# First x tile loaded ahead of the constants, and part of the key setup moved into the first key slots

### What is the reference?

```python
y = rms_norm(x, norm_g[0, 0])                 # x: 2048 x 1024
xx = shift_right(y, 1) - y
xk = y + xx * mu[2]
k = xk @ w_rkv[1]                             # 1024 x 1024
w = -softplus(-(w0 + tanh(xw @ w1) @ w2)) - 0.5   # w1: 1024 x 64, w2: 64 x 1024
a = sigmoid(a0 + (xa @ a1) @ a2)              # a1: 1024 x 64, a2: 64 x 1024
kk = k * k_k; kk = kk / norm_per_head(kk)
k = k * (1 + (a - 1) * k_a)
...                                           # recurrence, output projection, conv FFN
```

### What does the change do?

The DMA of tile 0 of x is issued before the small DMAs of the constants instead of after them (panels 0 and 1 stay after them). On ScalarE the list ahead of slot 0 interleaves panels 0 to 3 with the two halves of tile 0's split; panels 4 to 7 go to slots 0 to 3, wa2 to slot 4, the squares of tile 1 to slot 1 and its root to slot 2. VectorE's low parts of panels 4 to 7 go to slots 0 to 3, the mean and reciprocal of tile 1 to slots 1 and 2. Tile 0's shift is made in two halves, the second after the first half of the blend; TensorE's first 12 matmuls wait for the first half's low part alone.

```diff
 def fill_constants(...):   # sync engine
+                first_loads(sp)
                 ...        # the constants' ten DMAs
-                first_loads(sp)
+                more_loads(sp)
 # ScalarE
                 scale_x(0)
-                for p in range(4):
-                    high_panel(p)
+                high_panel(0)
+                high_panel(1)
                 high(0, 0)
+                high_panel(2)
                 high(0, 1)
-                for p in range(4, KC):
-                    high_panel(p)
-                act.wait_ge(wa2_loaded, 32)
-                nc.scalar.activation(wa2[:, HI, :], wa2_raw[:, :], ACT.Copy).then_inc(wa2_hi, 1)
-                square_x(1)
-                root_x(1)
+                high_panel(3)
+                def high_wa2():
+                    act.wait_ge(wa2_loaded, 32)
+                    nc.scalar.activation(wa2[:, HI, :], wa2_raw[:, :], ACT.Copy).then_inc(wa2_hi, 1)
 # ScalarE's slot
                         tt, p = keys_of
+                        if n == 1:
+                            square_x(1)
+                        if n == 2:
+                            root_x(1)
                         if p == 2:
                             take_hidden(tt)
+                        if n < 4:
+                            high_panel(4 + n)
+                        if n == 4:
+                            high_wa2()
                         take_k(tt, p)
 # VectorE
+                def shift_first(half):
+                    if half == 0:
+                        dve.wait_ge(carried, CREDIT + 1)
+                        dve.wait_ge(yt_ready, CREDIT + 2 * TB)
+                    qs = slice(4 * half, 4 * half + 4)
+                    V.tensor_tensor(raw[:, qs, :], yT[0][:, qs, 0:T], yT[0][:, qs, 1:T + 1], ALU.subtract).then_inc(first_shifted, 1)
                 take_y(0)
-                shift(0)
+                shift_first(0)
                 blend(0, 0)
+                shift_first(1)
+                low_first(0)
                 low_panel(0)
-                low_first(0)
                 blend(0, 1)
                 low_first(1)
                 for p in range(1, 4):
                     low_panel(p)
-                for p in range(4, KC):
+                def low_late_panel(p):
                     dve.wait_ge(wk_hi, p + 1)
                     V.tensor_tensor(...)
-                mean_x(1)
-                invert_root(1)
 # VectorE's slot
+                    if n == 1:
+                        mean_x(1)
+                    if n == 2:
+                        invert_root(1)
+                    if n < 4:
+                        low_late_panel(4 + n)
 # TensorE's keys
-                    pe.wait_ge(mix_lo, CREDIT + 2 * (tt + 1))
+                    pe.wait_ge(mix_lo, CREDIT + (half + 1 if n == 0 else 2 * (tt + 1)))
```

More of the change, by code:

```diff
@@ L215, in constants, with fill_constants @@
     return k
-def fill_constants(nc, k, a, rows, spare, pv, credited, first_loads):
+def fill_constants(nc, k, a, rows, spare, pv, credited, first_loads, more_loads):
     with ExitStack() as c:
@@ L368, in project_keys_values @@
         lora_loaded = sem("lora_loaded"); lora_scaled = sem("lora_scaled"); wa2_loaded = sem("wa2_loaded"); wa2_hi = sem("wa2_hi"); wa2_lo = sem("wa2_lo")
-        heads_set = sem("heads_set")
+        heads_set = sem("heads_set"); first_shifted = sem("first_shifted")
         set_up = sem("set_up")
@@ L374, in first_loads, with more_loads @@
             sp.dma_start(xb[:, :, :], x_rows[0:TB, :, :].rearrange("n p d -> p n d")).then_inc(x_loaded, 16)
+        def more_loads(sp):
             for p in range(2):
@@ L380, in load_panel @@
               .then_inc(wk_loaded[p % 4], 16)
-        fill_constants(nc, k, a, weights.arena[:, 0:P], weights.arena[:, P:P + 1], pS[:, 0:P], credited, first_loads)
+        fill_constants(nc, k, a, weights.arena[:, 0:P], weights.arena[:, P:P + 1], pS[:, 0:P], credited, first_loads, more_loads)
         SET_UP = 7
@@ L864, in blend @@
                 def blend(tt, half):
-                    dve.wait_ge(xx_ready, CREDIT + tt + 1)
+                    if tt == 0:
+                        dve.wait_ge(first_shifted, half + 1)
+                    else:
+                        dve.wait_ge(xx_ready, CREDIT + tt)
                     mu = MU_K if tt < NT else MU_V
```

### What did one profiled run look like?

One profiled execution on the slowest core, in us unless ns is written; L12 is line 12 of the kernel. 1 busy time (PEld: TensorE's weight loads), 2 busy tenths in 40 slices (PEclk: granted clock), 3 DMA queues, 4 the chain that ended last, 5 costly groups with the idle time before them and its releaser, 6 DMA issues. The chain is left out here.

```text
span 1484.5 us, 37209 instructions; the slowest of 8 cores (1469.5 to 1484.5 us)
## 1 busy us (share of the span) xinstructions
PE 1356.7 (91%) x15301; PEld 1213.4 (82%) x15301; DVE 979.1 (66%) x1510; ACT 796.4 (54%) x1439; POOL 553.5 (37%) x484
## 2 busy tenths in 40 slices
PE   1799899989989999976999999999999999999996
PEld 1788888878877788875889999999997777999996
DVE  5338876786798725145657677776776645777776
ACT  3357676666665421332667776667665424544444
POOL 2013322331464421634343544544534320244432
PEclk9999999999999999996999999999999999999999
DMA  5525542443467753265152222122311108365550
GB/s 143 98 56 111 132 107 69 115 121 94 131 153 195 196 153 125 78 186 191 52 187 88 66 82 83 64 89 71 119 59 38 45 30 223 93 181 173 170 171 29
DMA packets 152053, 169.55 MB, mean 114 GB/s; under 512 B 8830, under 2 KB 134990, under 8 KB 151886
## 3 DMA queue, kind: packets, MB, share of 16 engines
q1 hardware_dynamic: 151886, 167.18, 39.6%
HBM read 115.11 MB, written 52.04 MB: 113 GB/s over the span
## 5 line engine op out<-in xcount | busy, mean ns | idle before, releaser
L1750 DVE CAST_PREDICATED t<-masks_memory,bank_inv 128x512 f16<-128x512 uint32 x128 | 91.2, 712 | 95.6 <-PE bank_inv L1949 90.0
L1691 ACT ACTIVATE u<-bank_inv 128x512 f16<-128x512 f32 (+1 forms) x192 | 111.3, 598 | 78.5 <-PE bank_inv L1930 76.3
L574 POOL TENSOR_TENSOR arena<-arena 128x256 f32<-128x256 f32 x64 | 50.6, 791 | 239.1 <-ACT arena L715 214.2
L2150 POOL TENSOR_TENSOR w_split<-w_raw,w_split 128x1024 fp32r<-128x1024 f32 x22 | 77.6, 3529 | 161.9 <-ACT w_split L2266 161.9
L1070 PE MATMUL pK<-mix_even,weights 128*128 128x256 f32 x768 | 117.0, 304 | 14.9 <-issue 14.9
L1070 PE MATMUL pK<-mix_odd,weights 128*128 128x256 f32 x768 | 120.1, 309 | 0.9 <-POOL mix_odd L583 0.9
L1070 PEld LDWEIGHTS pK<-mix_even,weights 128*128 128x128 f32 x768 | 104.6, 197 | 18.6 <-issue 15.2
L1070 PEld LDWEIGHTS pK<-mix_odd,weights 128*128 128x128 f32 x768 | 106.6, 200 | 5.2 <-POOL mix_odd L583 1.1
L1591 POOL TENSOR_TENSOR x_sum<-x 128x512 f32<-128x512 bf16 x32 | 37.0, 1156 | 197.3 <-ACT x L1691 197.3
L1579 POOL TENSOR_TENSOR tT<-att_b,masks_memory 128x1024 f16<-128x1024 f32 x32 | 76.1, 2377 | 53.7 <-DVE att_b L1808 53.7
L1750 DVE CAST_PREDICATED tT<-masks_memory,bank_inv 128x512 f16<-128x512 uint32 x128 | 90.0, 703 | 4.4 <-PE bank_inv L1949 2.9
(11 more groups left out here) (314 smaller groups left out, 3897.4 us busy)
## 6 DMA issues: line engine op xcount, KB each, us to landing
scratch_rows<-arena SPq DMA_DIRECT2D x64, 386.0 KB, 4.0
w_raw<-in_ffn_w_in_dram SPq DMA_DIRECT2D x44, 512.0 KB, 5.2
first_rows<-scratch_rows SPq DMA_DIRECT2D x16, 772.0 KB, 4.8
rows<-scratch_rows SPq DMA_DIRECT2D x16, 772.0 KB, 5.4
w_raw<-in_ffn_w_out_dram SPq DMA_DIRECT2D x22, 512.0 KB, 6.2
xb<-in_x_dram SPq DMA_DIRECT2D x8, 1024.0 KB, 11.2
y_normed<-y_both SPq DMA_DIRECT2D x8, 1024.0 KB, 11.3
y_both<-y_normed SPq DMA_DIRECT2D x7, 1028.0 KB, 9.4
```

What stands on the lines that cost most here:

```text
L574: G.tensor_tensor(out_rows[i][:, :, SA:SA + C], kk[i][:, :].rearrange("q (c t) -> q c t", t=C), ex[i][:, PRE, :, 0:C], ALU.mult).then_inc( ...
L1691: nc.scalar.activation(out, in_, ACT.Copy, scale=scale).then_inc(took["act"][chain_of[name]][g], 1)
L1750: V.copy_predicated(halves_of_heads(table, m, part), halves(mask.bitcast(u32), m, part).unsqueeze(1).to_broadcast([P, GH, HC // m, m]), b. ...
L2150: nc.gpsimd.tensor_tensor(split(f % 2, LO, OUT), raw[slot(f)][:, OUT, :], split(f % 2, HI, OUT).bitcast(f32), ALU.subtract).then_inc(w_lo_ ...
```

### What were the times without the change?

| What | us |
|---|---|
| Time, median of 3 (1480.28 to 1519.09) | 1484.49 |
| Span of the profiled execution, slowest core | 1484.5 |
| TensorE matmul busy | 1356.7 (91%) |
| VectorE busy | 979.1 (66%) |
| ScalarE busy | 796.4 (54%) |
| Core 7, 0 to 20 us: TensorE busy / ScalarE / VectorE | 3.59 / 8.38 / 3.60 |
| Core 7, 20 to 36 us | 1.14 / 4.88 / 14.58 |
| Core 7, 36 to 60 us | 16.11 / 9.55 / 8.07 |
| Core 7, 60 to 90 us | 28.64 / 12.79 / 9.24 |

### Did it help?

The kernel now needs 0.57% less time.

With the change the kernel takes 1476.69 us (median of 11 runs, 1469.34 to 1517.13) where the kernel before takes 1486.65 us on the same occasions (11 runs). The ratio is 0.9943, 95% interval 0.9919 to 0.9967: 8.5 us, or 0.57%, faster (0.0057 x 1486.65). Ratios here leave out the executions in which the cores of one half of the chip ran at a lower clock and took some per cent longer, such as the one of 1517.13 us. Within 2% the result counts as the same; the gain is clear of the noise, and it is 0.63 of the 13.5 us forecast.

A forecast was written before the change was run, and what follows sets the result against it. TensorE was taken to bound the key stage from slot 2 on, so the win lay before that: 9 us plus 5 to 6, less 1 to 1.5, net 13.5, from 1484.5 to 1471 us, 8 times in 10 between 1463 and 1478.

The forecast's parts named there:

- Term 1: Ahead of slot 0's keys: TensorE's 7.89 us wait for ScalarE goes entirely, next twelve matmuls not slowed (about 1 us); together 9 us.
- Term 2: Slot 0's hidden layer starts earlier: x first about 1.5 us, half the shift 1.2, split and low parts 3; 5 to 6 us.
- The slow VectorE operation: Panel 0's low part, 3.37 us instead of about 1.2 while GpSimd works, may stay and eat a part of the gain.
- Term 3: Slot 3: VectorE must finish panel 7 before tile 1's transposes; 1 to 1.5 us of new TensorE wait, against the gain.

### Why was the prediction too high?

The direction was right, and so was the place. **The main cause of the measured gain is that TensorE no longer waits for ScalarE's take of slot 0's keys.** That wait was 7.89 us on the slowest core before (5.82 to 8.32 on the eight cores, 7.20 on the mean) and is gone after; the twelve matmuls behind it took 2.77 to 3.12 us before and take 1.78 after. Instants below are the start of ScalarE's square of a slot's keys, mean of the eight cores. With the late panels, the low-rank weights and tile 1's squares moved into the slots and nothing else changed, slot 3's is at 56.8 us, where the kernel before has it at 65.4 and the whole change at 54.4. With the moves undone and all the rest kept, slot 5's is at 76.5 us, later than the 74.6 of the kernel before. The moves are the gate, and the rest counts only behind it. VectorE's late work moved together with ScalarE's; that ScalarE's list is the one that counts is read from the wait, which ends with ScalarE's square on every core. The gate itself was held by loads: on core 7 before, ScalarE waited 9.7 us for the late panels and wa2 ahead of slot 0's keys.

The forecast was a gain of 13.5 us, the sum of three terms; 8.5 us were measured, and at slot 5 9.3 us, or 8.9 on the mean of three profiles of the whole change.

- **Term 1, the wait and the slow matmuls behind it, 9 us: right.** 8.6 us at slot 3 with the moves alone, and 8.8 when that run was repeated.
- **Term 2, an earlier slot 0, 5 to 6 us: this is the step that failed.** It measured about 2.1 us (at slot 3, 56.8 and 56.7 us with the moves alone against 54.4 to 54.8 with the whole change). Its parts:
  - *Loading x first was to give 1.5 us.* Tile 0's scaling starts at 14.1 us on the mean before and 14.0 after. The figure had been read off core 7, where it moved from 15.6 to 13.6. On cores 0, 2, 4 and 6 the constants were there at 5.7 to 5.8 us and the scaling at 12.5 to 12.8; with x ahead of them the constants' transpose waits until 8.5 to 9.4 us, and these cores scale at 13.5 to 14.4. The mean of the transpose went from 7.0 to 8.9 us. The Trainium skill, "DMA: Bandwidth & Descriptors", section "Queues, rings and completion order", says that on each DMA engine the descriptors of an issuer's row are consumed in ring order; by that, the constants move behind the 1 MB, and the traces agree, with a transpose 2.0 us later.
  - *The shift in halves and the low parts out of the way were to give over 4 us.* The first half did get ready earlier, but the second did not. Of the low parts only panel 0's stood ahead of a half, and it still stands ahead of the second. VectorE has the same work to do between the start of the shift and the split of the second half, in another order: 12.66 us on the mean before, 12.56 after. So that split starts at 32.6 us before and at 32.5 after. Half of slot 0's matmuls moved ahead of that point, and no more. With the halves taken out of the change, slot 5's square came 2.7 us later than the mean of the whole change (68.4 against 65.7).
  - *The slow VectorE operation, named as a risk, stayed.* While GpSimd works on the low-rank weights (22.70 to 29.74 us on core 7 after), four of VectorE's blends took 3.78 us where they take 1.67 alone. Before, four blends took 3.25 us and panel 0's low part 3.37 instead of 1.22. In all, VectorE's operations in this stretch took 3.6 us longer than alone on the mean of the cores before, and 3.4 after: the cost moved from one operation to the next. The Trainium skill, "SBUF — State Buffer", section "SBUF: two separate sides", tells of one port pair that the two engines share as an exclusive lock, held by whichever starts first when a VectorE operation with two SBUF inputs meets a GpSimd operation that reads SBUF; every VectorE operation that was stretched here has two SBUF inputs, which agrees.
- **Term 3, a new wait in slot 3, 1 to 1.5 us: right in kind, a little too small.** The wait for tile 1's transposes went from 0.44 to 2.05 us on every core. Between slots 3 and 5 the gain fell by 1.2 us on six cores and by 2.8 us on cores 2 and 6, where the matmuls behind the wait ran slower: their granted clock was 0.72 between 56 and 62 us, while on core 7 it stayed at 1.00. The mean is 1.6 us, and 1.8 over the three profiles of the whole change. With panel 7's high part put ahead of tile 1's scaling the wait was 0.44 us again, and slot 5's square came at 63.5 us, 2.2 us earlier than the 65.7 us mean of the whole change's three.

The lines behind term 2. Core 0, constants' transpose and scaling of tile 0, before and, below, after:

```profile
5.78 0.43 PE L264 MATMUL pS<-ident,arena 120*128 120x120 f32 x1 [5.78 <-DMA arena<-in_rwkv_mu_dram]
12.55 2.19 ACT L646 ACTIVATE xb<-xb,rstd 128x1024 f32<-128x1024 f32 x2 [0.23 <-DVE rstd L831]
```

```profile
8.49 0.43 PE L265 MATMUL pS<-ident,arena 120*128 120x120 f32 x1 [8.49 <-DMA arena<-in_rwkv_mu_dram]
13.53 1.15 ACT L649 ACTIVATE xb<-xb,rstd 128x1024 f32<-128x1024 f32 x1 [0.23 <-DVE rstd L843]
```

Core 7, the split of the second half, before and, below, after. Core 7 gained 2.1 us by x first, and its split moved by 1.9; on cores 0, 2, 4 and 6 the split became later, 31.1 us on the mean before and 32.3 after.

```profile
34.28 1.23 DVE L942 TENSOR_TENSOR mix_even<-mix_raw,mix_even 128x1024 fp32r<-128x1024 f32 x1 [1.12 <-ACT mix_even L656]
```

```profile
32.34 1.23 DVE L964 TENSOR_TENSOR mix_even<-mix_raw,mix_even 128x1024 fp32r<-128x1024 f32 x1 [1.12 <-ACT mix_even L659]
```

Put together: 8.6 and about 2.1, less 1.8, is 8.9 us where 13.5 was forecast.

**That the gain would reach the end held on the mean, but not exactly.** In the first profiles the stages behind slot 5 took 3.4 us less than before in all, and on a second chip the cores' spans were 10.8 us shorter on the mean. On a third they were 4.5 us shorter, with 9 us gained at slot 5. The whole change came out at 0.9943, 0.9936 and 0.9999 of the kernel before on the three occasions. Most of that scatter arises between slots 5 and 63, where the mean of the cores went from 349.6 to 357.1 us with the whole change (352.1 before) and the cores that lost most of the granted clock by and large took longest; why one chip gives a kernel more of it than another stayed open.

### What carries over to other kernels?

Look for the gate first. A head start on an engine that next waits for another engine's list is worth nothing until that list is shortened, so undo the one part you believe in and keep all the others. Size a term on all cores, not on the slowest alone: here the early load won 2 us on core 7 and lost 1.0 to 1.7 us on every second core. When something is to be started earlier, add up what the engine still has to do ahead of the last thing waited for: another order of the same list moves only what comes first in it. When the parts of a change are below half a per cent, judge them by an instant in the trace soon after the edit, and use whole times for the whole change only.

### What did the runs show of the hardware that was not expected?

- With the constants loaded first, the eight cores fall into two kinds. Cores 0, 2, 4 and 6 have their constants at 5.6 to 5.9 us, cores 1, 3, 5 and 7 at 8.0 to 8.4 us, and the x tile about 2.8 us apart too. It was so in the kernel before, in both profiles of the moves alone and in the whole change with x put back. With x first all were at 8.0 to 10.0 us and the two kinds were gone. Core 6 of the kernel before:

```profile
5.77 0.43 PE L264 MATMUL pS<-ident,arena 120*128 120x120 f32 x1 [5.77 <-DMA arena<-in_rwkv_mu_dram]
```

- A wait of 2.05 us on a TensorE that had been over 90% busy for the ten us before was followed by a drop of the granted clock on two cores of eight (2 and 6) and by none on the others. Core 6 and core 7 after, in stretches around that wait:

```profile
44.00:54.00 10.00, 9.16 (x68) 8.62 (x66) 2.40 (x3) 7.51 (x13) 0.00 (x0) 1.00 0.97 138
54.00:56.00 2.00, 0.80 (x6) 0.65 (x7) 1.79 (x6) 0.37 (x1) 1.56 (x1) 1.00 0.06 9
56.00:62.00 6.00, 6.00 (x38) 5.82 (x37) 5.87 (x10) 0.68 (x2) 0.81 (x1) 0.72 0.67 134
```

```profile
46.00:56.00 10.00, 9.51 (x70) 8.92 (x68) 2.05 (x2) 7.51 (x13) 0.00 (x0) 1.00 0.69 95
56.00:58.00 2.00, 0.44 (x4) 0.42 (x4) 2.00 (x5) 0.72 (x1) 1.20 (x1) 1.00 0.00 0
58.00:64.00 6.00, 6.00 (x48) 5.76 (x47) 5.66 (x10) 0.75 (x2) 1.17 (x1) 1.00 0.63 72
```

The same six us held 38 matmuls on the one and 48 on the other.
